# Page table issued later, gate maxima in two parts, and down weight tiles released run by run

## The diff under test

GpSimd issues the eight page table transfers after its constants and the diagonal tiles, where before they came first. The gate maxima are made in two functions: the first stays at job GATE_JOB + 1, the second comes at GATE_JOB + 3, and the ScalarE part that reads them moves from GATE_JOB + 3 to GATE_JOB + 5. In the down stage every run of a weight tile has its own count on `d_hi` and `d_lo`; TensorE takes the odd tiles' pieces in the order 0 to 21 and waits for a run when it comes to its first piece. An activation that loads the square root's table moves behind the first call of `down_act`. The last tile still waits for all its runs.

```diff
+        PAIR_RUNS = len(dhi_runs[0]) + len(dhi_runs[1])
+        run_start = [[k0 for k0, _, _ in runs] for runs in dhi_runs]
...
 # GpSimd
-            src = A["page_table"]
-            for b in range(NB):
-                pool.dma_start(idx[:, b:b + 1], bass.AP(src.tensor, src.offset + 16 * b, [[1, 16], [0, 8], [1, 1]]),
-                               allow_slow_non_contiguous=True).then_inc(S("idx_in"), 16)
             g.memset(small[:, 0:1], EPS)
...
             last.then_inc(S("pool_step"), 1)
+            src = A["page_table"]
+            for b in range(NB):
+                pool.dma_start(idx[:, b:b + 1], bass.AP(src.tensor, src.offset + 16 * b, [[1, 16], [0, 8], [1, 1]]),
+                               allow_slow_non_contiguous=True).then_inc(S("idx_in"), 16)
             pool.wait_ge(S("rows_moved"), 16)
...
 # ScalarE
-                if n == GATE_JOB + 3:
+                if n == GATE_JOB + 5:
                     act.wait_ge(S("gates_dve"), 2)
...
                 for k0, n, where in dhi_runs[s]:
-                    last = a.activation(where, draw[s][:, k0:k0 + n, :].rearrange("p k n -> p (k n)"), ACT.Copy)
-                last.then_inc(S("d_hi"), 1)
+                    a.activation(where, draw[s][:, k0:k0 + n, :].rearrange("p k n -> p (k n)"), ACT.Copy).then_inc(S("d_hi"), 1)
...
-            a.activation(small[0:1, 6:7], small[0:1, 3:4], ACT.Sqrt)
             act.sem_inc(S("d_sq"), 1)
             down_act(0, 0, 16, True, False)
+            a.activation(small[0:1, 6:7], small[0:1, 3:4], ACT.Sqrt)
...
 # TensorE
-            def down_pe(s, mn, first=False):
-                pe.wait_ge(S("d_lo"), mn + 1)
+            def down_pe(s, mn, seen, first=False):
+
+                if s == 0:
+                    pe.wait_ge(S("d_lo"), seen + 1)
                 if not first:
                     pe.wait_ge(S("d_add"), mn + 1)
                 for q in range(NFF):
-                    k = FIRST[q]
+                    k = q if s else FIRST[q]
+                    if s and k in run_start[s]:
+                        pe.wait_ge(S("d_lo"), seen + (run_start[s].index(k) + 1))
...
-            pe.wait_ge(S("d_lo"), KD)
+            pe.wait_ge(S("d_lo"), 4 * PAIR_RUNS)
...
 # VectorE
-            def gate_maxima():
+            def gate_sums():
+
                 dve.wait_ge(S("act_stat"), 4)
...
                 link(v.tensor_copy(r0, irow))
+
+            def gate_maxima():
+
                 link(v.tensor_tensor(r0[:, starts], r0[:, starts], m0[:, :], ALU.max))
...
                 if n == GATE_JOB + 1:
+                    gate_sums()
+                if n == GATE_JOB + 3:
                     gate_maxima()
...
-            def split_down_dve(s, mn):
-                dve.wait_ge(S("d_hi"), mn + 1)
-                for k0, n, where in dhi_runs[s]:
-                    last = v.tensor_tensor(dlo[s][:, k0:k0 + n, :].rearrange("p k n -> p (k n)"),
-                                           draw[s][:, k0:k0 + n, :].rearrange("p k n -> p (k n)"), where.bitcast(F32),
-                                           ALU.subtract)
-                last.then_inc(S("d_lo"), 1)
+            def split_down_dve(s, seen):
+
+                for r, (k0, n, where) in enumerate(dhi_runs[s]):
+                    dve.wait_ge(S("d_hi"), seen + (r + 1))
+                    v.tensor_tensor(dlo[s][:, k0:k0 + n, :].rearrange("p k n -> p (k n)"),
+                                    draw[s][:, k0:k0 + n, :].rearrange("p k n -> p (k n)"), where.bitcast(F32),
+                                    ALU.subtract).then_inc(S("d_lo"), 1)
```

More of the change, by code:

```diff
@@ L1625, in _ @@
             pe.wait_ge(S("u_pad"), NFF + 1)
-            down_pe(0, 0, first=True)
+            down_pe(0, 0, 0, first=True)
             pe.wait_ge(S("u_fo"), NFF + 1)
@@ L1629, in _ @@
                 for x in range(2):
-                    down_pe((1 + x) % 2, it * 2 + (1 + x))
+                    down_pe((1 + x) % 2, it * 2 + (1 + x), it * PAIR_RUNS + (1 if x == 0 else PAIR_RUNS))
                     turn_y(x % 2, it * 2 + (1 + x))
-            pe.wait_ge(S("d_lo"), KD)
+            pe.wait_ge(S("d_lo"), 4 * PAIR_RUNS)
             pe.wait_ge(S("d_add"), KD)
@@ L2390, in _, with down_dve @@
                 act_lo(n)
-            def down_dve(s, mn, split, turned):
-                if split:
-                    split_down_dve(1 - s, mn + 1)
+            def down_dve(s, mn, seen, turned):
+                split_down_dve(1 - s, seen)
                 dve.wait_ge(S("d_mm"), mn + 1)
@@ L2415, in _ @@
             dve.sem_inc(S("d_out"), 2)
-            down_dve(0, 0, True, False)
+            down_dve(0, 0, 1, False)
             dve.wait_ge(S("u_fof"), 1 + NFF)
@@ L2420, in _ @@
                 for x in range(2):
-                    down_dve((1 + x) % 2, it * 2 + (1 + x), True, True)
+                    down_dve((1 + x) % 2, it * 2 + (1 + x), it * PAIR_RUNS + (PAIR_RUNS if x == 0 else PAIR_RUNS + 1), True)
             def last_sum(n):
```

## The program it belongs to

```python
xn = rmsnorm(x, g_mix)
q, kvc, kvs, kvw, gt, mu, mv, mo, mi, mf = split(xn @ w_in)      # the projection jobs
# gates of the mLSTM: log-sigmoid, running sum, running maximum
logf = log_sigmoid(mf + b_fg)
cum  = cumsum(logf);  m_t = running maximum of (cum + m, dmat)
...
past_cmp = pool_cmp[page_table]                                   # paged rows, gathered by the table
...
up, f_new = causal_dwconv(rmsnorm(h, g_ffn) @ w_up, f_buf, w_fconv)
a, g = split(up)
y = h + (silu(g) * a) @ w_down                                    # the down stage
```

## The kernel as it stood

| | |
|---|---|
| median of 3 runs | 1116.52 us (1112.72 to 1119.17) |
| profiled execution | 1114.97 us, span 1113.2 us |
| TensorE matmul busy | 1025.8 us (92%) |
| VectorE busy | 608.0 us (55%) |
| ScalarE busy | 403.2 us (36%) |
| GpSimd busy | 149.8 us (13%) |
| mean granted TensorE clock | 0.974 |

### Its profile

One profiled execution on the slowest core, in us unless ns is written; L12 is line 12 of the kernel. 1 busy time (PEld: TensorE's weight loads), 2 busy tenths in 40 slices (PEclk: granted clock), 3 DMA queues, 4 the chain that ended last, 5 costly groups with the idle time before them and its releaser, 6 DMA issues.

```text
span 1113.2 us, 19251 instructions
## 1 busy us (share of the span) xinstructions
PE 1025.8 (92%) x7776; PEld 922.0 (83%) x7776; DVE 608.0 (55%) x1302; ACT 403.2 (36%) x758; POOL 149.8 (13%) x204
## 2 busy tenths in 40 slices
PE   2999999999999879988779999999999999899996
PEld 2999898999766646664447999999999999899996
DVE  3536652444276655664776346666666677922232
ACT  4212421333144344436564233232434343512212
POOL 4000020320121300024650000010000000000000
PEclk9999999999899989988999999999999999999998
DMA  6461062652511244343003222222222222331312
GB/s 175 165 191 39 21 211 92 213 199 106 231 42 41 86 205 193 117 125 117 1 1 150 78 77 79 79 78 79 78 78 78 78 78 54 93 85 52 104 52 85
DMA packets 81626, 114.26 MB, mean 103 GB/s; under 512 B 10022, under 2 KB 72584, under 8 KB 79199
## 3 DMA queue, kind: packets, MB, share of 16 engines
q1 hardware_dynamic: 75231, 70.60, 20.7%
q0 software_dynamic: 6336, 42.84, 10.3%
HBM read 103.33 MB, written 13.59 MB: 105 GB/s over the span
## 4 chain that ended last, share of the span: by engine, by line
PE 79%; DVE 9%; ACT 4%; DMA 3%; issue 3%; SPq 0%; POOL 0%; DVEq 0%; ACTq 0%; PEldq 0%
PE banks L1578 13%; PE banks L1576 11%; PE banks L1092 5%; PE banks L1614 5%; PE banks L1613 4%; PE banks L1037 4%; PE banks L1040 4%; PE banks L1041 4%; PE banks L1076 3%; PE banks L1531 3%; PE banks L1530 2%; PE banks L1645 2%; PE banks L1354 1%; PE banks L1279 1%; PE banks L1290 1%
## 5 line engine op out<-in xcount | busy, mean ns | idle before, releaser
L1578 PE MATMUL banks<-xnT_r,RB_r 128*128 128x320 f32 x352 | 109.7, 312 | 0.0
L1578 PE MATMUL banks<-xnT_r,ring_r 128*128 128x320 f32 x352 | 109.4, 311 | 0.0
L1576 PE MATMUL banks<-xnT_r,RB_r 128*128 128x256 f32 x352 | 103.2, 293 | 0.0
L1576 PE MATMUL banks<-xnT_r,ring_r 128*128 128x256 f32 x352 | 98.8, 281 | 0.0
L1578 PE MATMUL banks<-RC_r,RB_r 128*128 128x320 f32 x264 | 82.3, 312 | 0.0
L1576 PE MATMUL banks<-RC_r,RB_r 128*128 128x256 f32 x264 | 74.2, 281 | 0.0
L1092 PE MATMUL banks<-RA,RB 128*128 128x128 f32 (+1 forms) x512 | 71.6, 281 | 2.2 <-ACT RA L639 1.4
L2283 DVE TENSOR_TENSOR ring_r<-ring,RB_r 128x2048 fp32r<-128x2048 f32 x22 | 49.4, 2288 | 38.1 <-ACT RB_r L856 38.1
L1576 PEld LDWEIGHTS banks<-xnT_r,RB_r 128*128 128x128 f32 x352 | 67.0, 190 | 1.2
L1092 PEld LDWEIGHTS banks<-RA,RB 128*128 128x128 f32 x512 | 64.8, 190 | 3.8 <-ACT RA L639 2.3
L1576 PEld LDWEIGHTS banks<-xnT_r,ring_r 128*128 128x128 f32 x352 | 67.6, 192 | 0.0
(11 more groups left out here) (646 smaller groups left out, 2933.8 us busy)
## 6 DMA issues: line engine op xcount, KB each, us to landing
ring<-in_w_up_dram SPq DMA_DIRECT2D x22, 1024.0 KB
ring<-in_w_in_dram SPq DMA_DIRECT2D x11, 1024.0 KB, 5.4
ring<-in_w_down_dram SPq DMA_DIRECT2D x8, 1408.0 KB, 7.0
RB<-in_state_win_dram SPq DMA_DIRECT2D x8, 512.0 KB, 5.8
out_win_s_dram<-in_state_win_dram POOLq DMA_DIRECT2D x1, 4032.0 KB
xsp<-RC SPq DMA_DIRECT2D x1, 2304.0 KB, 7.5
xT<-xsp SPq DMA_DIRECT2D x1, 2304.0 KB, 13.8
RA<-in_x_prompt_dram SPq DMA_DIRECT2D x4, 512.0 KB, 6.1
```

The source lines that it names most:

```text
L1576: t.matmul(ps[4 + par][:, w * UA:(w + 1) * UA], wk[:, w, k, c], x[:, 0:UA], skip_group_check=True, **first)
L1578: last = t.matmul(ps[2 * par + w][:, 0:UB], wk[:, w, k, c], x[:, UA:T], **on)
```

## Expected

TensorE, 92% busy, was taken to bound the kernel, so only shortening its waits pays. Terms 2.8 + 4.9 + 0.3 = 8.0 us; 1116.5 - 8.0 = 1108.5 us, expected between 1103.5 and 1113.5 us.

## On the chip

Run time went down by 1.3%.

The changed kernel takes 1103.41 us, the median of 6 runs (1101.16 to 1106.18); the kernel before, beside it, 1115.22 us (6 runs, 1111.05 to 1119.17). The ratio is 0.987, with a 95% interval of 0.984 to 0.990. The medians give a gain of 11.8 us; the ratio would be 14.5 us of the kernel before, and its interval, 11 to 18 us, holds both. Of the 5.1 us between forecast and measured time, 1.3 lie in the base: the forecast started from 1116.5 us, and the kernel before measured 1115.2 us beside the changed one.

A forecast was written before the change was run, and what follows sets the result against it.

The forecast's parts named there:

- The page table: Start of the kernel: TensorE waits 14.9 us for the prompt's DMA, so only less traffic beside that load helps: 0.3 us.
- The gate maxima: Projection jobs: evacuation comes between the two parts, TensorE's one 2.8 us wait goes, no lasting wait follows; gain 2.8 us.
- The down stage: First odd tile: its first split piece is released early, TensorE's 3.8 us wait and about 1.4 us of slow clock go; gain 4.9 us.
- No fixed transfer behind: Whole kernel: the 8.0 us gain lies nearly all on TensorE's chain and behind no fixed transfer.
- The way to slower: Table issued near 30 us lands after VectorE wants it near 52 us, evacuations held some 10 us: 1118 us; slower 0.04.

## Afterwards

### Why the prediction was right in two terms and wrong in the third

The main cause of the outcome is three waits of TensorE that shrank: 2.8 us among the projection jobs, 3.8 us at the first odd tile of the down stage, and some 4 us at the start of the kernel. The forecast added up 2.8, 4.9 and 0.3 us for them, so the one at the start was put at about a fifteenth of its size. Made alone, the later page table gave about 4.7 us (ratio 0.9958, 0.9929 to 0.9987), the down stage's runs 6.0 us (0.9946, 0.9923 to 0.9969) and the divided gate maxima 2.1 us (0.9981, 0.9965 to 0.9997). Together that is 12.8 us; the whole change measured 11.8 us by the medians and 14.5 us by the ratio 0.987. The page table's 4.4 us above its term are more than the 3.8 us by which the gain by the medians exceeded the forecast 8.0.

**The page table: the failed step.** The prediction said that GpSimd's 4.31 us of issues do not matter, since TensorE waits there for the prompt's load, and that "only less traffic beside that load can help: 0.3 us". The mechanism was the right one and its size was not. In the four profiles with the whole table issued first, TensorE's first wait was 14.9, 16.4, 16.3 and 16.0 us, and in the three without it 11.8, 11.7 and 11.3 us: 4.3 us by the means. GpSimd's issues are indeed not the cause: eight transfers of one element each in the table's old place held GpSimd 4.26 us, and the wait was 11.3 us. Eight transfers of 128 four-byte elements in the same place made it 16.3 us. The 0.3 us stood in the sum without a working. The share of their own queue could not have given the size: it was 256 packets and 1.3% of the 16 engines' time in the first 16 us with 128 elements and with one alike. A sign that could be read before the run was the rate of all transfers: it breaks off from about 390 to 123 GB/s at 4.4 us, some 3 us after the first of these transfers was issued, while most of the prompt is still to come, and stays low until 16 us. It was a sign and not a size, since in the changed kernel the rate also dips, to 133 GB/s, for 1.2 us.

The Trainium skill, in "DMA: Bandwidth & Descriptors", section "Rules for kernel authors", says that a last dimension that is not contiguous becomes one descriptor for each element, and in section "Queues, rings and completion order" that each engine changes between the queues that have work at every packet. By that, the table's elements, each in a row of its own, would be many small descriptors whose packets take turns with the prompt's on the engines. The waits of 16.3 us with 128 elements and 11.3 us with one agree with it, but do not prove it: the records, 256 packets in both cases, do not show the elements, and the single steps inside an engine are in no trace here. Shown is that the whole table's transfers lengthen the wait; how they do so is argued.

**The gate maxima: right.** The gate maxima stood ahead of one evacuation that TensorE waited for. With them in two parts the evacuation was to come between the parts, and the second part, beside a weight split, to leave no lasting wait. TensorE's wait of 2.8 us there is gone, and of its two waits on that line, 3.1 us together, one of 0.3 us is left; nothing came up at a later job, and the projection jobs whose output lies by rows took 2.9 us less in the changed kernel and with this part alone.

**The down stage: right.** 3.8 us of wait and 1.4 us of slow clock behind it were to go, less some tenths for nine more semaphore waits: 4.9 us. From the first down matmul to the last tile the profiles show 5.3 us in the changed kernel and 5.5 us with this part alone. In the stretch just behind the wait the granted clock had been 0.71 (975 to 980 us); in the changed kernel, where TensorE does not idle ahead of that tile, it is 1.00 (960 to 975 us; the tile starts at 965.93). The first run was out less than 0.1 us before TensorE took it, so the whole of that wait went by a narrow margin. How much of the gain comes from the counts by run and how much from the moved table load was not tried; by an estimate from the rows before, where that load kept ScalarE from the copies for some 1.4 us, the move alone could not take away all 3.8. The extra waits on runs cost nothing that shows.

**No fixed transfer behind.** The forecast took it that no transfer of fixed time stands behind these gains and takes them back. TensorE lost 2.3 us of its lead between the projection jobs and the up stage, which looks like a gain given back. It is hardly the change's: with the down stage alone changed, so that projections and attention are those of the kernel before, the same stretch took 3.4 us longer than in the one profile of before, and with the whole table put first as well as later 0.1 us less. In the other three kernels, each with one part of the change or a variant of it, it took 2.1 to 4.0 us longer. The stretch varies by that much from one profile to another, and the profile of before was a quick one; what makes it vary is not settled. The mean granted clock goes with it: between 190 and 300 us it was 0.98 in the two quickest profiles and 0.95 to 0.97 in the five others, and between 300 and 600 us 0.92 to 0.94.

**The way to slower.** The forecast's strongest way to a longer time, that the later table lands after VectorE wants it and holds up the evacuations by some 10 us, did not come. The table, issued at 25.9 to 29.7 us, landed 7.9 us (median) after issue and was read at 48.5 us; VectorE waited for nothing there.

### What to carry to other kernels

A wait for a large load is not settled by its size: look at the rate of all transfers in that stretch, and where it stays low, at what else was issued just before; then move that one thing alone and measure. Here the transfers of single elements did better behind the load that the first work waits for, and their cost was not in their own queue's share. When several terms are added up, the one that was put down as small without a measurement is the one to check against the trace.

### What the runs showed of the hardware

Eight transfers that GpSimd issued, of 0.5 KB each, slowed a load of 2.6 MB on another queue: TensorE's wait for the prompt in it was 11.6 us in the mean of three profiles without them and 15.9 us in the mean of four with them. Their records do not show it: 256 packets and about 1.3% of the engines' time, with 128 elements or with one. The issue of such a transfer took GpSimd 0.5 us in both cases (4.31 and 4.26 us for eight).

TensorE's matmuls ran at about half their rate for 3.3 us after the 3.8 us of idle time in the kernel before, 0.27 us for one where it is 0.15 later (granted clock 0.71 in the mean from 975 to 980 us, the levels being 1.2 and 2.4 GHz), so a wait of 3.8 us was worth 5.3. The 1.7 us of idle time inside the first down tile of the changed kernel, up to 962.64 us, were not followed by that: the granted clock is 1.00 in the mean from 960 to 975 us.
